# Attention's value products with the values loaded and scaled, turned probabilities moved

## What was changed

The scaling by the reciprocal row sum moves from the results' rows (one operation a tile, 128x128) to the probabilities (one operation a head, 128x384 or 128x256), ahead of their transposes. The value product swaps its operands: the values of one head (64 columns) are loaded as weights and the turned probabilities (128 columns) are moved, so the result arrives with channels on the partitions. The two heads' products alternate block by block and write partitions 0 to 63 and 64 to 127 of the same bank. The 128x128 turn and its buffers go. VectorE's order within a tile becomes: bias of two tiles ahead, reciprocals and scaling of the next tile, copy of the tile two behind.

```diff
@@ VectorE
-                def normalise(t):
-                    u = 2 * t % P_SLOTS
-                    dve.wait_ge(p_rec, hp * NT + (t + 1))
+                def scaled(j):
+                    nk, u = TILES[j // 2][1] * P, j % P_SLOTS
+                    dve.wait_ge(p_rec, hp * NT + (j // 2 + 1))
                     apart(dve, dve_passed)
+                    dve.tensor_scalar(p_sb[u][:, 0:nk], p_sb[u][:, 0:nk], row_rec[:, u:u + 1], None, ALU.mult)\
+                       .then_inc(p_scaled, 1)
+
+                def attended(t):
                     dve.wait_ge(pv_done, hp * 20 + (2 * t + 2))
-                    if t >= 2:
-                        dve.wait_ge(o_turned, hp * NT + t)
-                    dve.tensor_tensor(o_rows[t % 2][:, :].rearrange("p (h n) -> p h n", n=DH),
-                                      bank(t % 2, P).rearrange("p (h n) -> p h n", n=DH),
-                                      row_rec[:, u:u + 2].rearrange("p (h o) -> p h o", o=1)
-                                      .broadcast_to([P, 2, DH]), ALU.mult).then_inc(o_scaled, 1)
-
-                def attended(t):
-                    dve.wait_ge(o_turned, hp * NT + (t + 2))
...
                 for t in range(NT):
-                    reciprocals(t)
+                    if t == 0:
+                        reciprocals(0)
+                        for j in range(2):
+                            scaled(j)
                     for j in (2 * t + AHEAD, 2 * t + AHEAD + 1):
                         if j < 20:
                             add_bias(j)
-                    if t >= 1:
-                        normalise(t - 1)
+                    if t + 1 < NT:
+                        reciprocals(t + 1)
+                        for j in (2 * t + 2, 2 * t + 3):
+                            scaled(j)
                     if t >= 2:
                         attended(t - 2)
-                normalise(NT - 1)
                 attended(NT - 2)
                 attended(NT - 1)
@@ TensorE
                 def transposed(j):
-                    pe.wait_ge(p_exp, hp * 20 + (j + 1))
+                    pe.wait_ge(p_scaled, hp * 20 + (j + 1))
...
-                def attend(j):
-                    t, hh = j // 2, j % 2
+                def attend(t):
                     first, blocks, _ = TILES[t]
-                    cols = slice(DH * hh, DH * hh + DH)
-                    pe.wait_ge(p_copied, hp * 20 + (j + 1))
-                    if j == 0:
+                    pe.wait_ge(p_copied, hp * 20 + (2 * t + 2))
+                    if t == 0:
                         pe.wait_ge(h_v, hp * 3 + 3)
                     if t >= 2:
                         pe.wait_ge(o_out, hp * NT + t)
-                    product(bank(t % 2, DH, first=DH * hh),
-                            [(pT[j % 4][:, k, :], v_tok[:, first + k, cols]) for k in range(blocks)])\
-                        .then_inc(pv_done, 1)
-
-                def turned(t):
-                    pe.wait_ge(o_scaled, hp * NT + (t + 1))
-                    pe.transpose(bank(t % 2, P, first=P), o_rows[t % 2][:, :], ident[:, :]).then_inc(o_turned, 1)
+                    for k in range(blocks):
+                        for hh in range(2):
+                            part = slice(DH * hh, DH * hh + DH)
+                            op = pe.matmul(bank(t % 2, P, part), v_tok[:, first + k, part], pT[(2 * t + hh) % 4][:, k, :],
+                                           start=k == 0, stop=k == blocks - 1)
+                            if k == blocks - 1:
+                                op.then_inc(pv_done, 1)
...
                     if t >= 1:
-                        for j in (2 * t - 2, 2 * t - 1):
-                            attend(j)
-                    if t >= 2:
-                        turned(t - 2)
-                for j in (18, 19):
-                    attend(j)
-                turned(NT - 2)
-                turned(NT - 1)
+                        attend(t - 1)
+                attend(NT - 1)
```

More of the change, by code:

```diff
@@ L235, in build @@
         tail_at = Z[0]
-        o_rows = [z(f"o_rows{u}", [P, P]) for u in range(2)]
-        assert Z[0] <= nc.sbuf_usable_end
         Z[0] = Z0
@@ L458, in build @@
         p_rec = sem("p_rec")
-        o_scaled = sem("o_scaled")
-        o_turned = sem("o_turned")
+        p_scaled = sem("p_scaled")
         p_tr = sem("p_tr")
@@ L1191, in _ @@
             dve.sem_inc(o_out, 1)
-            dve.sem_inc(o_turned, 1)
             dve.sem_inc(lo_dve, LEAD)
@@ L1376, in attended @@
                             [:, TILE_COLS * t:TILE_COLS * t + TILE_COLS, :]
-                        src = bank(t % 2, P, first=P).rearrange("p (c r) -> p c r", r=ROWS)
+                        src = bank(t % 2, P).rearrange("p (c r) -> p c r", r=ROWS)
                     else:
                         out = onaT_s[:, bass.ds(hp, 1), P * t - S_PROMPT:P * t - S_PROMPT + P]
-                        src = bank(t % 2, P, first=P).rearrange("p (o n) -> p o n", o=1)
+                        src = bank(t % 2, P).rearrange("p (o n) -> p o n", o=1)
                     dve.tensor_scalar(out, src, 1.0, None, ALU.mult).then_inc(o_out, 1)
```

## The program it belongs to

```python
s = jnp.einsum('bqhd,bqnhd->bhqn', q_r, k_r).astype(jnp.float32) * scale + bias[None]
p = jax.nn.softmax(s, axis=-1).astype(v.dtype)
return jnp.einsum('bhqn,bqnhd->bqhd', p, v_r)
```

## Baseline

| what | value |
|---|---|
| time, median of 3 runs | 2415.04 us (2414.37 to 2415.33) |
| span of the profiled execution, first to last instruction | 2413.6 us |
| TensorE (PE) busy | 2310.5 us, 96% |
| VectorE (DVE) busy | 1559.1 us, 65% |
| ScalarE (ACT) busy | 1355.6 us, 56% |
| GpSimd (POOL) busy | 482.8 us, 20% |
| mean granted TensorE clock | 0.984 of full |
| chain that ended last, TensorE's share | 87% |

### One profiled run, no edit

One profiled execution on the slowest core, in us unless ns is written; L12 is line 12 of the kernel. 1 busy time (PEld: TensorE's weight loads), 2 busy tenths in 40 slices (PEclk: granted clock), 3 DMA queues, 4 the chain that ended last, 5 costly groups with the idle time before them and its releaser, 6 DMA issues.

```text
span 2413.6 us, 43505 instructions
## 1 busy us (share of the span) xinstructions
PE 2310.5 (96%) x17700; PEld 2099.3 (87%) x17700; DVE 1559.1 (65%) x2008; ACT 1355.6 (56%) x1930; POOL 482.8 (20%) x302
## 2 busy tenths in 40 slices
PE   7999999999999993999999999999999999999997
PEld 6887788888878983999999999999999999999996
DVE  5433343312233573788888888888888888888884
ACT  5024454423231231777767777777777776767773
POOL 1032212344430353110210210210110111111010
PEclk9999999999999996999999999999999999999999
DMA  8211111233353446788988988988988988988982
GB/s 204 53 40 27 30 30 32 64 97 91 101 175 118 140 145 216 231 292 293 311 288 293 316 288 294 316 286 295 315 285 297 313 286 295 302 290 291 302 290 69
DMA packets 398210, 506.87 MB, mean 210 GB/s; under 512 B 32658, under 2 KB 254505, under 8 KB 398032
## 3 DMA queue, kind: packets, MB, share of 16 engines
q1 hardware_dynamic: 390464, 478.91, 59.1%
q0 software_dynamic: 7568, 25.44, 5.2%
HBM read 478.94 MB, written 25.36 MB: 209 GB/s over the span
## 4 chain that ended last, share of the span: by engine, by line
PE 87%; DVE 5%; ACT 4%; issue 2%; DMA 1%; POOL 1%; SPq 0%; DVEq 0%; POOLq 0%
PE ps L2014 33%; PE ps L1680 25%; PE ps L2017 16%; PE ps L1914 4%; ACT w_hi L1125 2%; PE ps L1706 2%; DVE w_lo L560 2%; PE ps L1828 1%; PE ps L1838 1%; PE ps L2053 1%; PE ps L2004 1%; PE ps L2005 1%; PE ps L2054 1%; DMA m_raw<-in_w_in 0%; DVE act_f L1620 0%
## 5 line engine op out<-in xcount | busy, mean ns | idle before, releaser
L560 DVE TENSOR_TENSOR w_lo<-raw,w_hi 128x2048 bf16<-128x2048 f32 x380 | 867.2, 2285 | 157.4 <-ACT w_hi L1125 157.0
L1125 ACT ACTIVATE w_hi<-raw 128x2048 fp32r<-128x2048 f32 x384 | 731.8, 1907 | 0.0
L2014 PE MATMUL ps<-x_hl,w_hi 128*128 128x320 f32 x4096 | 727.6, 320 | 3.5 <-DVE x_hl L1601 3.5
L2014 PEld LDWEIGHTS ps<-x_hl,w_hi 128*128 128x128 f32 x4096 | 605.7, 189 | 4.2 <-issue 3.8
L2017 PE MATMUL ps<-x_b,w_lo 128*128 128x160 bf16 x4096 | 372.8, 234 | 0.0
L2014 PE MATMUL ps<-act_hl,w_hi 128*128 128x320 f32 x2048 | 339.9, 316 | 0.0
L2017 PEld LDWEIGHTS ps<-x_b,w_lo 128*128 128x128 bf16 x4096 | 271.3, 98 | 52.5 <-issue 0.2
L2014 PEld LDWEIGHTS ps<-act_hl,w_hi 128*128 128x128 f32 x2048 | 301.5, 188 | 1.4
L913 POOL DMA_INDIRECT y_out<-ye_p,idx_scatter x16 | 82.9, 5178 | 783.5 <-DVE ye_s L1641 783.5
L1144 ACT ACTIVATE lows<-ps 128x320 f32<-128x320 f32 x256 | 112.3, 439 | 201.9 <-PE ps L2017 201.9
L2017 PE MATMUL ps<-act_b,w_lo 128*128 128x160 bf16 x2048 | 169.5, 233 | 0.0
(11 more groups left out here) (247 smaller groups left out, 2717.0 us busy)
## 6 DMA issues: line engine op xcount, KB each, us to landing
raw<-in_w_g SPq DMA_DIRECT2D x64, 2048.0 KB, 9.5
raw<-in_w_u SPq DMA_DIRECT2D x64, 2048.0 KB, 9.7
raw<-in_w_d SPq DMA_DIRECT2D x64, 2048.0 KB, 10.3
m_raw<-in_w_in SPq DMA_DIRECT2D x48, 512.0 KB, 5.1
h_raw<-in_w_in SPq DMA_DIRECT2D x12, 512.0 KB, 4.2
m_w<-in_w_na SPq DMA_DIRECT2D x24, 256.0 KB, 2.8
m_w<-in_w_fo SPq DMA_DIRECT2D x24, 256.0 KB, 3.0
x_in<-in_x SPq DMA_DIRECT2D x10, 512.0 KB, 4.3
```

The costliest lines, as they stand in the source:

```text
L560: engine.tensor_tensor(unit(w_lo, v), raw_half(v), unit(w_hi, v).bitcast(F32), ALU.subtract)\
L1125: act.activation(unit(w_hi, w), raw_half(w), ACT.Copy).then_inc(hi_ready, 1)
L2014: pe.matmul(out, unit(w_hi, v)[:, k, cols], hl[:, k, :, :].rearrange("p a n -> p (a n)"), start=k == 0, stop=False)
```

## Forecast, written ahead of the run

TensorE was taken to bound the attention stretch; paced tiles gain 15 us, last tiles and ends 8, first tiles lose 3, leaving 20 us: forecast 2395 us, 2384 to 2408 in eight cases of ten.

## Measured

The kernel now needs 0.57% less time.

| what | before | after |
|---|---|---|
| median time | 2414.7 us (4 runs) | 2401.62 us (2400.33 to 2402.67, 4 runs) |
| span of the profiled execution | 2413.6 us | 2398.5 us (its own time 2400.33 us) |

The ratio is 0.9943 (95% interval 0.9929 to 0.9957): 13.1 us, or 0.57%, faster, clear of the measurement's noise. The forecast was 20 us, with a range that holds the result.

A forecast was written before the change was run, and what follows sets the result against it.

The forecast's parts named there:

- TensorE sets the pace in the tiles, before and after: Attention stretch: TensorE busy for all 19.50 us, ScalarE 13.86, VectorE 11.26; after the change both still just below TensorE.
- The alternating products overlap, 0.75 us a tile: Value products of a full tile: two heads writing different output-partition halves overlap, twelve records taking 0.75 us instead of 1.28.
- Without the turn's 0.32 us a tile takes about 2.5, 0.55 less: Paced tiles, about seven per head pair: turn's 0.32 us certainly removed, TensorE about 2.5 us a tile, gaining 0.55 (15 us).
- VectorE stays just below TensorE, at 0.37 us a scaling: VectorE per tile: loses 0.29 us row scaling, gains two 128x384 scalings at 0.37 each, going from 1.76 to about 2.2 us.
- The last tiles and the end of a pass gain 2 us: Last three tiles and end, where TensorE waits for scaling, turn and copy: gain about 2 us a head pair (8 us).
- The first tile loses 0.8 us a pass: First tile of each head pair: transposes now wait for reciprocal and two scalings, losing about 0.8 us a pair (3 us).
- the forecast's 5 us a pass: Whole attention stretch, four head pairs: gains of 15 and 8 us less a loss of 3 us leave 20 us.

## Review

### Why the prediction was right, and where its sum failed

The main cause of the gain: the value products of two heads, each 64 columns wide, run beside each other in the two column halves of TensorE's array. Twelve product records, which with the turn took 1.49 us of a tile, take 0.81, and a paced tile takes 2.46 us in place of 3.05. In the trace after, the two heads' records start in pairs, one pair every 0.11 us; a head's records alone, and whole-array records, also start 0.11 us apart, but one at a time. When every product was made to fill all 128 columns, with the rest of the change in place, the twelve took 1.43 us, the tile 3.00, and the kernel 2417.5 us: the whole gain was gone.

*TensorE sets the pace in the tiles, before and after.* Right: it was busy for all of 12.50 us of paced tiles after the change, with ScalarE at 10.84 and VectorE at 10.26.

*The alternating products overlap, 0.75 us a tile.* Right (0.81). The reasoning went from the scores, which work in two halves of the rows, to products in two halves of the columns, and the runs bear it out. The Trainium skill's page "TensorEngine Tiling (Array Packing)", section "Key Properties", states both sides: different tiles can load and multiply in parallel, and changing the tiling mode drains the engine. The trace agrees with the first (0.81 us against 1.43), and is in keeping with the second: a gap of 0.16 us stands ahead of the narrow loads, and none stood ahead of the wide ones. The order of issue is only a part of it: issued head by head, with the halves at work together for a part of the time, the products took 1.08 us and the kernel 2404.5.

*Without the turn's 0.32 us a tile takes about 2.5, 0.55 less.* The figure came true, but not by the forecast's working. It counted 0.84 us for the scores, 0.61 for the transposes, 1.28 for the products and 0.32 for the turn, from one weight load (PEld) to the next:

```profile
195.00 1.42 PEld L1680 LDWEIGHTS ps<-v_tok,pT 128*128 128x128 f32 x12
...
196.28 0.20 PEld L1857 LDWEIGHTS ps<-ident,o_rows 128*128 128x128 f32 x1
```

With the products at 0.75 and no turn these terms make 2.20 us, 0.85 less; why the sum went on with 2.5, the forecast doesn't say, and with 0.85 it would have come to some 29 us. Counted the same way, the tile after is 0.84, 0.81 and 0.81, together 2.46: the products' loads now wait, so the transposes' share is 0.20 longer, and the products are 0.06 above the estimate. Nor was the turn's 0.32 certain: with whole-array products and no turn a tile was only 0.05 us shorter than before. That 2.5 was close is luck as far as the record shows.

*VectorE stays just below TensorE, at 0.37 us a scaling.* Right: two scalings of 384 columns took 0.75 us, where nothing disturbed them.

*The last tiles and the end of a pass gain 2 us.* Too low: from the last scores to the next stage the first pass took 9.02 us before and 5.42 after, 3.6 us less. Besides, the clock stayed up: in the trace before, the stretches after two of the passes ran at a granted clock of 0.57 to 0.59, and none did after; that is another 2.7 us which the sum didn't have. That the shorter waits at the ends did it is argued from the traces and not shown by a run of its own: two passes of the kernel before ended with waits as long and no fall.

*The first tile loses 0.8 us a pass.* This step failed. The sum had the first three tiles of a pass 0.85 us ahead (three times 0.55, less 0.8). In the first pass they came out 2.86 us behind, and in the fourth pass collisions of the same kind ate the pass's whole gain (27.95 us before, 27.94 after). The prediction priced the scaling by its own length and not by what runs beside it. GpSimd splits the next weights at that moment, and a scaling that starts during the subtraction ends only after it: two scalings took 1.89 us in place of 0.62, in the fourth pass 3.48 in place of 0.75. TensorE stood still for 2.06 us, and afterwards its granted clock was 0.56 on the mean of 3.8 us, mostly the lower of its two levels, 1.2 GHz. The fall made up about half of the 2.43 us by which a pass with this wait was longer than an undisturbed one: with the products issued head by head the same wait came in the first three passes, and the pass with a fall took 1.2 us longer than the two without. With those splits moved behind the pass's last scaling the kernel took 2392.3 us, 9.3 less; the first pass then gained 5.55 us on the kernel before, close to the forecast's 5 us a pass. That sum holds two errors that cancel: even undisturbed the first three tiles were 0.44 us behind and not 0.85 ahead, and the last ones made up for it. The same move in the kernel before changed nothing (ratio 0.9997, 0.9988 to 1.0007). The Trainium skill's page "SBUF — State Buffer", section "Who interferes with whom", has a rule for it: VectorE in a mode that uses two ports, which `tensor_scalar` can enter, and GpSimd exclude each other for a whole instruction, and whoever comes second waits. The trace agrees in time (the transposes start 0.2 us after GpSimd is done); that the ports are the cause, no run here shows, since no scaling of another mode was tried.

So a pass without collisions gained 5.55 us, 22 us in four, about what the forecast had, and the collisions took back about 13 of it: 7.3 us in the first three passes (about 2.43 each) and 5.7 in the fourth. Of these 5.7 us, 5.1 lie in the tiles up to the last scores, which took 21.95 us, and 16.83 with the splits moved; the rest is worked out from the first pass with the splits moved. The clock after the passes gave 2.7 us. With 3.2 us of difference outside the passes, whose cause is open, that makes up the 15.1 us between the two profiled executions. The forecast's sum had neither the collisions nor the clock; that the time still fell in its range is in part luck.

### What to carry to other kernels

Where two heads give 64 output channels each, as here, let the values be the loaded operand and write the two heads to the two halves of the partitions: the products overlap, and the result needs no turn. Before an operation is moved ahead on the critical path, look in the timeline at what the *other* engines do at that moment; a short VectorE operation from SBUF to SBUF can last as long as the GpSimd operation beside it. Read a start and an end of a loop apart from its paced middle, and read the granted clock of the stretches behind each wait.

### What the runs showed of the hardware

- A VectorE scaling of 128x256 in SBUF, 0.62 us for two, took 1.89 us for two beside a GpSimd subtraction of 128x1024. In the kernel before, bias additions of 128x384, which take one operand from PSUM, kept their 0.55 to 0.56 us beside the same subtraction.
- A wait of 2.06 us on TensorE was followed in the first pass by 3.8 us at a mean granted clock of 0.56. With the products issued head by head it was followed by a fall in the first pass (0.56 over 3.85 us) and by none in the next two. A wait of 0.79 us was not followed by any fall.
- Value products of 64 columns, 128 moved: twelve records 0.81 us in alternation, 1.08 head by head; eight records 0.60 in both orders; with 128 columns loaded, twelve take 1.43 us. One half alone and the whole array both start a record every 0.11 us; two halves start a pair in that time.
- Ahead of the loads of 64-column products stood a gap of 0.16 us; ahead of 128-column ones none.
